# A dense feed-forward in 14 units of 256 columns, with the gate and up weights stationary

**Profile.** How to read it: one execution, slowest core, us unless ns; L and a number is a source line. 1 busy time by engine, 2 the same in 40 slices (tenths; PEclk the granted TensorE clock), 3 DMA queues, 4 the chain that set the end, 5 groups by cost and what they waited for, 6 DMA issues and landing times.

```text
span 1974.8 us, 25344 instructions
## 1 busy us (share of the span) xinstructions
PE 1959.9 (99%) x9380; PEld 1626.1 (82%) x9380; DVE 1534.9 (78%) x1445; ACT 1251.4 (63%) x1235; POOL 105.7 (5%) x164
## 2 busy tenths in 40 slices
PE   8999999999999999999999999999999999999998
PEld 7887888888888887788878888888888888888886
DVE  7877667655555777777669988989888988988996
ACT  6566545454434456655566777877767776776775
POOL 4300000000000210000000100100000000000030
PEclk9999999999999999999999999999999999999999
DMA  8544655455555544566479999999999999999995
GB/s 290 163 150 149 179 191 171 149 182 188 185 191 182 171 150 156 164 204 215 154 267 362 378 400 382 388 372 379 387 374 397 364 389 386 364 392 380 385 393 201
DMA packets 203698, 539.16 MB, mean 273 GB/s; under 512 B 10265, under 2 KB 34401, under 8 KB 203617
## 3 DMA queue, kind: packets, MB, share of 16 engines
q1 hardware_dynamic: 200784, 529.38, 74.3%
q0 software_dynamic: 2304, 8.39, 1.2%
q10 hardware_dynamic: 528, 0.29, 0.0%
HBM read 529.64 MB, written 8.39 MB: 272 GB/s over the span
## 4 chain that ended last, share of the span: by engine, by line
PE 98%; DVE 1%; ACT 0%; DMA 0%; issue 0%; SPq 0%; DVEq 0%; ACTq 0%
PE bank L2701 15%; PE bank L2699 15%; PE bank L2700 15%; PE bank L2254 13%; PE bank L2256 13%; PE bank L2255 13%; PE bank L2631 3%; PE bank L2302 2%; PE bank L2629 1%; PE bank L2778 1%; PE bank L2320 1%; PE bank L2342 1%; PE bank L2713 0%; PE bank L2711 0%; PE bank L2712 0%; PE bank L2793 0%
## 5 line engine op out<-in xcount | busy, mean ns | idle before, releaser
L877 ACT ACTIVATE w_hi<-raw 128x2048 fp32r<-128x2048 f32 x336 | 628.6, 1922 | 122.5 <-DMA raw<-in_moe_w_gu 80.6
L1410 DVE TENSOR_TENSOR expert_lo<-raw,w_hi 128x2048 fp32r<-128x2048 f32 x280 | 630.2, 2294 | 20.6 <-ACT w_hi L877 20.5
L2699 PE MATMUL bank<-w_hi,stat 128*128 128x512 f32 x1312 | 514.2, 392 | 0.0
L2701 PE MATMUL bank<-w_hi,stat 128*128 128x512 f32 x1312 | 511.0, 390 | 0.0
L1391 DVE TENSOR_TENSOR low_in_place<-raw,w_hi 128x2048 fp32r<-128x2048 f32 (+1 forms) x161 | 367.5, 2285 | 134.9 <-ACT w_hi L871 134.4
L2254 PE MATMUL bank<-w_hi,stat 128*128 128x512 f32 (+1 forms) x1168 | 458.3, 392 | 0.0
L2255 PE MATMUL bank<-low_in_place,stat 128*128 128x512 f32 (+1 forms) x1168 | 453.1, 388 | 0.0
L2256 PE MATMUL bank<-w_hi,stat 128*128 128x512 f32 (+1 forms) x1168 | 453.1, 388 | 0.0
L871 ACT ACTIVATE w_hi<-raw 128x2048 fp32r<-128x2048 f32 (+1 forms) x161 | 305.8, 1904 | 220.5 <-DMA raw<-in_dense_w_gu 60.2
L2700 PE MATMUL bank<-expert_lo,stat 128*128 128x512 f32 x1088 | 423.4, 389 | 0.0
L2701 PEld LDWEIGHTS bank<-w_hi,stat 128*128 128x128 f32 x1312 | 246.2, 188 | 51.6
(11 more groups left out here) (346 smaller groups left out, 1438.7 us busy)
## 6 DMA issues: line engine op xcount, KB each, us to landing
raw<-in_moe_w_gu SPq DMA_DIRECT2D x224, 1024.0 KB, 7.5
raw<-in_moe_w_down SPq DMA_DIRECT2D x112, 1024.0 KB, 8.4
raw<-in_w_in SPq DMA_DIRECT2D x55, 1024.0 KB, 4.9
raw<-in_dense_w_gu SPq DMA_DIRECT2D x28, 1024.0 KB, 5.1
raw<-in_w_xkv SPq DMA_DIRECT2D x16, 1024.0 KB, 5.3
raw<-in_dense_w_down SPq DMA_DIRECT2D x14, 1024.0 KB, 5.1
raw<-in_w_branch SPq DMA_DIRECT2D x8, 1024.0 KB, 5.0
raw<-in_w_branch SPq DMA_DIRECT2D x16, 512.0 KB, 7.0
```

What stands on the lines that cost most here:

```text
L877: act.activation(expert_hi(b), expert_raw(b), ACT.Copy).then_inc(hi_done, 1)
L1410: dve.tensor_tensor(expert_low(b), expert_raw(b), f32_of(expert_hi(b)), ALU.subtract).then_inc(lo_done, 1)
L2699: pe.matmul(dst[:, :], x_hi, wh[:, at], start=start, stop=False)
L2701: ins = pe.matmul(dst[:, :], x_lo, wh[:, at], start=False, stop=stop)
```

**Old kernel.**

- median of three runs: 1976.48 us
- profiled execution: its own time / its span: 1977.02 us / 1974.8 us
- TensorE matmul (PE) busy: 1959.9 us (99%)
- weight loads (PEld, overlap PE): 1626.1 us (82%)
- VectorE (DVE) busy: 1534.9 us (78%)
- ScalarE (ACT) busy: 1251.4 us (63%)
- chain that ended last: PE 98%, DVE 1%
- granted TensorE clock: 0.999 of full speed

**Reference program.**

```python
def rms_norm(x, g):
    y = x * lax.rsqrt(jnp.mean(x * x, axis=-1, keepdims=True) + EPS)
    return y * g

def swiglu(h, w_gu, w_down):
    g, u = jnp.split(h @ w_gu, 2, axis=-1)
    return (jax.nn.silu(g) * u) @ w_down
...
        h = rms_norm(x, norm_ffn[layer])
        if layer % 2 == 0:
            x = x + swiglu(h, dense_w_gu[layer // 2], dense_w_down[layer // 2])
        else:
            x = x + moe_ffn(h, router_w[layer // 2], moe_w_gu[layer // 2], moe_w_down[layer // 2])
```

**Change tried.** The dense stage goes in 14 units of 256 hidden columns, a block each of gate, up and down. For gate and up, the weights are stationary and the tokens' high and low parts move: the weights' high part meets both (512 columns), their low part the high part alone (256 columns). The hidden values so come out with hidden columns along partitions, and the turnings are gone. VectorE adds the two halves of each bank. Since the tokens' scale now lies along the free axis, it is spread over all partitions once, by two small products of a matrix of ones with scaled identities, and multiplied into the gate sums; for up it is multiplied in at the end, with the residual. The down sums of all units stay in four banks of PSUM, and are added to `x` once. The last two units' down products are put in an order of their own. The loads take blocks of the new shapes. The diff, cut to its core (of the new engine code, the lines that stand after the change):

```diff
 def plan_dense(units):
-    order = [("g", 0, 0), ("u", 0, 0), ("g", 0, 1), ("u", 0, 1)]
+    order = [("g", 0), ("u", 0)]
     for u in range(1, units):
-        order += [(w, u, i) for w in "gu" for i in range(2)] + [("d", u - 1, i) for i in range(2)]
-    return order + [("d", units - 1, i) for i in range(2)]
+        order += [("g", u), ("u", u), ("d", u - 1)]
+    return order + [("d", units - 1)]
...
-        hid = view(area_a, 0, NT, 512)
-        silu_g = view(area_b, 0, NT, 512)
+        sum_g, sum_u = view(area_a, 0, 2, T), view(area_a, 512, 2, T)
+        silu_g, hid = view(area_b, 0, 2, T), view(area_b, 512, 2, T)
+        flat_gate = gate[:, :, :].rearrange("p t n -> p (t n)")
+        spread, all_ones, scale_row = view(flat_gate, 0, NT, P), view(flat_gate, 256, P), view(flat_gate, 512, T)
...
-            return stat1[:, part, 4 * (u % 2):4 * (u % 2) + 4, :]
+            return stat1[:, part, 2 * (u % 4):2 * (u % 4) + 2, :]
...
                 ins.then_inc(bank_sem(1, name), 1)
+            def dense_work(which, u):
+                if (which, u) == ("g", 0):
                     split_gain(0, "f2", stat0, "ffn", 2)
                     split_gain(0, "f3", stat0, "ffn", 3)
                     norm_scale(0, "ffn", tok)
+                elif which == "g":
+                    dense_silu_of(u)
+                elif which == "u":
                     if u == 0:
+                        dense_silu_of(0)
+                    act.wait_ge(dense_hid.sem, dense_hid.at(u, "hid"))
+                    if u >= 4:
+                        act.wait_ge(block_used, used_at(dense_block("d", u - 4)))
+                    act.activation(hidden_t(0, u), hid, ACT.Copy).then_inc(dense_hi.sem, 1)
+                elif u == UNITS - 1:
                     split_gain(1, "h0", stat0, "mix", 0)
                     split_gain(1, "h1", stat0, "mix", 1)
+            def dense_silu_of(u):
+                act.wait_ge(dense_scaled.sem, dense_scaled.at(u, "g"))
+                if u:
+                    act.wait_ge(dense_hid.sem, dense_hid.at(u - 1, "hid"))
+                act.activation(silu_g, sum_g, ACT.Silu).then_inc(dense_silu.sem, 1)
...
                 if layer == 0:
                     for n, step in enumerate(DENSE):
+                        if step[1]:
+                            hi_planned(MIX_BLOCKS + n + LEAD)
                         dense_work(*step)
-                        hi_planned(MIX_BLOCKS + n + LEAD)
+                        if not step[1]:
+                            hi_planned(MIX_BLOCKS + n + LEAD)
...
                 ins.then_inc(bank_sem(1, name), 1)
+            def dense_sums(which, u):
+                dve.wait_ge(block_used, used_at(dense_block(which, u)))
+                if u and which == "g":
+                    dve.wait_ge(dense_silu.sem, dense_silu.at(u - 1, "silu"))
+                for j in range(2):
+                    ins = dve.tensor_reduce((sum_g if which == "g" else sum_u)[:, j, :],
+                                            bank[2 * "gu".index(which) + j][:, :].rearrange("p (a n) -> p n a", a=2), AX.X, ALU.add)
+                ins.then_inc(dense_sum.sem, 1)
+            def dense_scale(u):
+                dve.wait_ge(dense_sum.sem, dense_sum.at(u, "g"))
+                dve.tensor_tensor(sum_g, sum_g, scale_row.rearrange("p (a n) -> p a n", a=1).broadcast_to([P, 2, T]), ALU.mult
+                                  ).then_inc(dense_scaled.sem, 1)
+            def dense_hidden(u):
+                dve.wait_ge(dense_sum.sem, dense_sum.at(u, "u"))
+                dve.wait_ge(dense_silu.sem, dense_silu.at(u, "silu"))
+                dve.tensor_tensor(hid, silu_g, sum_u, ALU.mult).then_inc(dense_hid.sem, 1)
+            def dense_low(u):
                 dve.wait_ge(dense_hi.sem, dense_hi.at(u, "hi"))
+                dve.tensor_tensor(hidden_t(1, u), hid, f32_of(hidden_t(0, u)), ALU.subtract).then_inc(dense_lo.sem, 1)
+            def dense_residual(half):
+                for t in range(NT):
+                    xs = x[:, t, half * 512:(half + 1) * 512]
+                    ins = dve.scalar_tensor_tensor(out=xs, in0=bank[4 + 2 * half + t][:, :], scalar=rs_ffn[:, t:t + 1], in1=xs,
+                                                   op0=ALU.mult, op1=ALU.add)
+                ins.then_inc(dense_acc.sem, 1)
+            def dense_work(which, u, n):
+                if (which, u) == ("g", 0):
                     split_gain(0, "f2", stat0, "ffn", 2)
                     split_gain(0, "f3", stat0, "ffn", 3)
                     dve.wait_ge(acc_free[CH["xo1"].parity].sem, acc_free[CH["xo1"].parity].at(0, "xo1"))
                     scale_of_rows(x, tok, rs_ffn, norm_dve, norm_act, 0, "ffn ")
+                    dve.memset(all_ones, 1.0)
                     for t in range(NT):
+                        ins = dve.tensor_scalar(spread[:, t, :], ident[:, :], rs_ffn[:, t:t + 1], None, ALU.mult)
+                    ins.then_inc(scales_spread, 1)
+                    lo_planned(n)
+                    dense_sums("g", 0)
+                elif (which, u) == ("u", 0):
+                    dense_sums("u", 0)
+                    dve.wait_ge(scales_full, 1)
+                    dve.tensor_copy(scale_row, bank[4][:, 0:T]).then_inc(scales_copied, 1)
+                    dve.wait_ge(scales_copied, 1)
+                    dense_scale(0)
+                    dense_hidden(0)
+                    lo_planned(n)
+                elif which == "g":
+                    dense_sums("g", u)
+                    dense_scale(u)
+                    if u == 1:
+                        dense_low(0)
+                    lo_planned(n)
+                elif which == "u":
+                    dense_sums("u", u)
+                    dense_hidden(u)
+                    if u == UNITS - 1:
+                        dense_low(u)
+                    lo_planned(n)
+                else:
+                    if u + 1 < UNITS - 1:
+                        dense_low(u + 1)
+                    elif u == UNITS - 1:
+                        dve.wait_ge(dense_half, 1)
+                        dense_residual(0)
                         split_gain(1, "h0", stat0, "mix", 0)
                         split_gain(1, "h1", stat0, "mix", 1)
+                        dve.wait_ge(block_used, used_at(dense_block("d", u)))
+                        dense_residual(1)
+                    lo_planned(n)
             def expert_work(j, o, first, last):
...
+            def turned_half(dsts, wh, wl, moving, k0):
+                for j, dst in enumerate(dsts):
+                    cols = slice(j * P, (j + 1) * P)
+                    whole, high = dst[:, :].rearrange("p (a n) -> p a n", a=2), dst[:, 0:T]
+                    steps = [(part, k) for part in ((0, 1) if k0 == 0 else (1, 0)) for k in range(k0, k0 + 4)]
+                    for part, k in steps:
+                        if part:
+                            ins = pe.matmul(high, wl[:, k, cols], moving[:, 0, k, :], start=False, stop=False)
+                        else:
+                            ins = pe.matmul(whole, wh[:, k, cols], moving[:, 0:2, k, :], start=(k == 0), stop=(k == KD - 1))
+                return ins
             def turned_products(layer, c, b, moving):
                 pe.wait_ge(lo_done, number(b) + (1 + SLOTS))
...
+            def dense_turned(which, u, k0):
+                b, two = dense_block(which, u), 2 * "gu".index(which)
+                wh, wl = turned_view(w_hi, b), turned_view(low_in_place, b)
+                return turned_half([bank[two], bank[two + 1]], wh, wl, stat0, k0)
+            def dense_down(u, h, tiles):
+                b = dense_block("d", u)
+                wh, wl = turned_view(w_hi, b, D), turned_view(low_in_place, b, D)
+                cols = slice(h * 512, (h + 1) * 512)
+                for t in tiles:
+                    rows, dst = slice(t * P, (t + 1) * P), bank[4 + 2 * h + t][:, :]
+                    for k in range(2):
+                        x_hi, x_lo = hidden_t(0, u)[:, k, rows], hidden_t(1, u)[:, k, rows]
+                        first, last = u == 0 and k == 0, u == UNITS - 1 and k == 1
+                        pe.matmul(dst, x_hi, wh[:, k, cols], start=first, stop=False)
+                        pe.matmul(dst, x_hi, wl[:, k, cols], start=False, stop=False)
+                        ins = pe.matmul(dst, x_lo, wh[:, k, cols], start=False, stop=last)
+                return ins
+            def dense_ready(which, u):
+                pe.wait_ge(lo_done, number(dense_block(which, u)) + (1 + SLOTS))
+            def dense_first_units():
+                emptied(0, "f1")
+                dense_ready("g", 0)
+                dense_turned("g", 0, 0)
+                feed_rows(0, 1)
+                dense_ready("u", 0)
+                dense_turned("u", 0, 0)
+                emptied(0, "f3")
+                dense_turned("g", 0, 4).then_inc(block_used, 1)
+                dense_turned("u", 0, 4).then_inc(block_used, 1)
```

(125 more changed lines are left out.)

**Estimate beforehand.** TensorE, busy through the whole dense stage, was taken as the bound. The terms -6.1 + 4.5 + 0.4 + 2 + 2 gave +2.8 us, so about 1979.3 us, range 1975.0 to 1984.0.

**Effect.** The kernel needs nearly the same time, 0.44% more.

The changed kernel takes 1985.97 us (median of six runs, 1984.79 to 1986.44) against 1976.83 us of the kernel before on the same chip: 9.1 us slower, a ratio of 1.0044 with a 95% interval of 1.0034 to 1.0055. The predicted range ended at 1984.0 us.

The account below looks back on a forecast made before the run.

Parts of the forecast that it names:

- The turnings: In the dense stage, seven groups of eight turnings on TensorE, 0.87 us each, go away: 6.1 us saved.
- The dearer blocks: Gate and up blocks, as 16 matmuls of 512 and 16 of 256, cost 0.16 us more each: 4.5 us over 28.
- The rival: Dense blocks stay at 5.45 us and the ends cost nothing: 1970.8 us; faster by over 0.2% was given 0.08.
- The spread of the scales: Two small products that spread the tokens' scales add an estimated 0.4 us.
- The first unit: Gate 0's sum waits on VectorE behind norm, table load, high and low parts; TensorE stalls an estimated 2 us.
- The end: Last units chain sum, product, high and low parts, and halve the cover after turning layer 1's rows: some 2 us more.

**Why the prediction was wrong.**

The forecast was 1979.3 us, 2.8 us over before; the kernel came out 9.1 us over. The main cause of the loss is ScalarE's order at the end of the dense stage. There, the split of layer 1's first rows came to stand behind the preparation of a weight block whose load had not landed. TensorE waited 5.8 us and then worked at a granted clock of 0.50 for the next 5.9 us. With the split alone put ahead of the preparation, the kernel took 1978.78 us, 1.4 us over the kernel before, where the change as it was lies 9.1 us over it: 7.7 us hang on the order of two pieces of work on one engine.

**The turnings: right.** The forecast was that 6.1 us fall away with the 56 transposes. The transposes are gone, and the gain of the steady state below agrees with that price.

**The dearer blocks: right.** The forecast took 5.61 us for a gate or up block from the cross-attention, where that form already ran, instead of 5.45 us. The dense stage shows 5.61 us for a block. A pair of new units takes 33.32 us against 33.57 us of one old unit, a gain of some 1.7 us over the stage, where 6.1 - 4.5 = 1.6 us were forecast. The rival, that narrow matmuls hide their weight switches as well as wide ones and a block stays at 5.45 us, is ruled out by the 5.61 us.

**The spread of the scales: right.** 0.4 us were forecast, an estimate without a source; the small products take 0.45 us in the chain of waits of a run in which nothing held them up.

**The first unit: right.** 2 us of stall were forecast, since the sum of gate 0 stands on VectorE behind the norm, a high part and a low part. The trace shows 1.5 us. With the split of layer 1's rows put first and gate 0 summed ahead of that low part too, the kernel took 1977.54 us instead of the 1978.78 us with the split alone, and the wait was gone.

**The end: the mechanism was missed, and this is the step that failed.** The prediction said that the last units "leave half as much cover after the turning of layer 1's rows: some 2 us more". The 2 us had no working behind them, and ScalarE's order was left out: the step holds only if ScalarE splits the rows as soon as they are turned. The diff says otherwise, in the loop over the steps: from unit 1 on, the preparation of the block five ahead goes before the step's own work. Inside the stage that costs nothing that the trace shows: between the wait in the first unit and the one at the end TensorE waits for nothing, not even for the sum, product, high and low parts behind the last up block, which the forecast counted among its 2 us. In the last step the own work is the split that TensorE needs next. The preparation waits for a load, the load for a slot, and the slot is released 12 matmuls later than in plain order. The measured price at the end is 5.8 us of wait and 3.1 us of a first block that takes 8.60 us instead of 5.45 us, together 8.9 us in place of 2. Before the change the split stood first, and TensorE had no wait there. The less cover that the forecast spoke of is real but small: with the split put first again, TensorE still waits 0.8 us.

The sum of what was measured is -6.1 + 4.5 + 0.4 + 1.5 + 8.9 = +9.2 us, and the kernel is 9.1 us slower. With the 0.8 us of wait that are left when the split goes first in place of the 8.9 us, the sum is +1.1 us, and that kernel was 1.4 us slower. With the first unit's wait taken away as well, the kernel was 0.2 us over before, no difference beyond the noise: with the two ends put right but for those 0.8 us, the exchange of operands gained nothing that these runs can show.

**How the two parts at the end share it.** With the last two units' products in plain order, so that the slot comes free 2.7 us earlier, and ScalarE's order left as it was, the kernel took 1982.64 us, 5.3 us over before, with 2.8 us of wait in its trace. So the late release doubles the wait, but only because the split stands behind the load. With the split first, the late release costs nothing that the trace shows.

**The clock was left out of the forecast.** The granted clock was 0.50 in the 5.9 us behind the wait of 5.8 us, and 1.00 again from 639.5 us on. With 24 products that compute nothing wanted put into the wait, the kernel took 1983.58 us, 6.2 us over before, and the granted clock was 1.00 in the block behind the wait: 2.9 us of the loss are the clock's and not the wait's. The Trainium skill names the two levels of TensorE's clock ("TensorE: Matmul & The Clock Gate", section "What's actually happening"): 1.2 GHz when idle and 2.4 GHz when busy. The trace agrees, at 0.43 us a product of 512 columns behind the wait and 0.23 us later.

**One late piece holds back what stands behind it.** ScalarE shows it here: it idled for 7.93 us ahead of the preparation, and the split, which could have begun at about 626 us, started at 630.75 us, as the preparation ended. The Trainium skill states the rule on the same page (section "Architectural detail: the array is 16× 32×32, not 1× 128×128"): ScalarE and VectorE take their work strictly in order. By that rule the diff already told that the split would stand behind the load, though not for how long.

**What to carry to other kernels.**

When a change moves preparation ahead of an engine's own work, go to the step where that work is needed at once, here the last of the stage, and ask which load the preparation waits for and which slot that load waits for. A steady state that comes out as forecast to within 0.2 us says nothing of the two ends: here it was worth a gain of 1.7 us, and the ends cost 10.8 us (0.4, 1.5 and 8.9). Price a long wait of TensorE with the slower products that follow it; here about half as much again came on top of the waits of 5.8 and 2.8 us, and no half clock behind those of 0.8 and 1.5 us.

**What the runs showed of the hardware.**

In the traces, the granted clock fell behind waits of 2.8 and 5.8 us (0.50), and not behind those of 0.8 and 1.5 us (1.00 in the 5.7 us behind each). The stretch at half clock was longer after the longer wait: at least 2.9 us behind 2.8 us of wait, and 5.9 us behind 5.8 us. These are one trace each; of the kernel with the wait of 2.8 us, three of ten executions were some 2 us faster at a mean granted clock of 0.999 instead of 0.998, so that the clock may not fall so far every time. A product of two pieces of 256 columns with the weights stationary takes 0.93 / 4 = 0.2325 us in the chain, one of 512 columns in one piece 0.227 us, and one of 256 columns 0.47 / 4 = 0.118 us: each of the two forms is some 5 ns dearer than its columns at the plain product's rate (0.227 and 0.227 / 2 = 0.1135 us), and 32 times 5 ns is the 0.16 us a block.
